# Reordering the weight stream: the c and x stage ahead of the z_b and k stage

**Profile.** The page is one execution under the profiler, slowest core; times in us unless marked ns, Lnnn a source line. Parts: engine busy times, 40 slices in busy tenths (PEclk is TensorE's granted clock), DMA queues, the critical chain, the costliest instruction groups (busy, mean ns, idle before and its releaser), DMA issues.

```text
span 275.5 us, 4161 instructions; the slowest of 8 cores (271.9 to 275.5 us)
## 1 busy us (share of the span) xinstructions
PE 264.3 (96%) x1554; PEld 231.8 (84%) x1554; DVE 224.6 (82%) x264; ACT 212.5 (77%) x349; POOL 0.7 (0%) x6
## 2 busy tenths in 40 slices
PE   7999999999999999999996899999999999999992
PEld 7899999988999999999995678877887788888891
DVE  0631578899969879877699999989969999999973
ACT  2333599999999797789798998179899887776363
POOL 1000000000000000000000000000000000000000
PEclk9999999999999999999999999999999999999997
DMA  6999999999999999999999999356969999997002
GB/s 175 305 313 352 335 350 338 343 343 337 353 340 335 306 328 332 324 335 347 339 352 337 347 339 310 152 168 243 350 241 283 327 285 354 328 346 280 2 0 76
DMA packets 11540, 80.24 MB, mean 291 GB/s; under 512 B 1280, under 2 KB 1536, under 8 KB 2048
## 3 DMA queue, kind: packets, MB, share of 16 engines
q1 hardware_dynamic: 11520, 79.98, 86.0%
HBM read 79.45 MB, written 0.52 MB: 290 GB/s over the span
## 4 chain that ended last, share of the span: by engine, by line
PE 52%; DVE 15%; DMA 13%; ACT 12%; issue 5%; DVEq 0%; SPq 0%; ACTq 0%
PE main L1108 14%; DMA raw<-weights 13%; PE main L1081 10%; PE main L1075 10%; PE main L1076 9%; DVE w_lo L759 9%; ACT w_hi L492 4%; ACT tap_products L479 4%; PE main L1121 2%; PE main L1127 2%; PE main L1120 2%; DVE conv_b L732 2%; ACT conv_b L670 1%; PE main L1149 1%; PE main L1143 1%
## 5 line engine op out<-in xcount | busy, mean ns | idle before, releaser
L759 DVE TENSOR_TENSOR w_lo<-raw,w_hi 128x2048 fp32r<-128x2048 f32 x56 | 126.9, 2284 | 14.8 <-ACT w_hi L492 14.8
L492 ACT ACTIVATE w_hi<-raw 128x2048 fp32r<-128x2048 f32 x56 | 106.0, 1909 | 18.4 <-DMA raw<-weights 10.5
L479 ACT ACTIVATE tap_products<-glu,param 128x128 f32<-128x128 f32 x184 | 57.1, 390 | 0.6 <-DVE conv_b L732 0.6
L1108 PEld LDWEIGHTS main<-u,raw 128*128 128x128 f32 x448 | 56.0, 190 | 1.0
L1108 PE MATMUL main<-u,raw 128*128 128x130 f32 (+1 forms) x448 | 56.5, 284 | 0.0
L1075 PE MATMUL main<-w_hi,u_hi 128*128 128x512 f32 x128 | 52.2, 408 | 0.0
L1076 PE MATMUL main<-w_hi,u_lo 128*128 128x512 f32 x128 | 50.5, 395 | 0.0
L732 DVE TENSOR_TENSOR conv_b<-conv_b,tap_products 128x512 f32<-128x512 f32 x46 | 31.7, 688 | 8.7 <-ACT tap_products L479 4.6
L1081 PE MATMUL main<-w_lo,u_hi 128*128 128x512 f32 x128 | 35.3, 397 | 0.2 <-DVE w_lo L759 0.2
L1081 PEld LDWEIGHTS main<-w_lo,u_hi 128*128 128x128 f32 x128 | 23.7, 188 | 6.9 <-DVE w_lo L759 1.3
L1075 PEld LDWEIGHTS main<-w_hi,u_hi 128*128 128x128 f32 x128 | 24.1, 188 | 4.8
(11 more groups left out here) (174 smaller groups left out, 318.2 us busy)
## 6 DMA issues: line engine op xcount, KB each, us to landing
raw<-weights SPq DMA_DIRECT2D x72, 1024.0 KB, 17.8
mem_cols<-mem_t SPq DMA_DIRECT2D x1, 1024.0 KB, 30.4
mem_rows<-mem SPq DMA_DIRECT2D x1, 1024.0 KB, 27.1
x_and_gains<-x_t SPq DMA_DIRECT2D x1, 640.0 KB, 6.1
x_res<-x_own SPq DMA_DIRECT2D x1, 512.0 KB, 9.8
final_gain<-final_g SPq DMA_DIRECT2D x1, 512.0 KB, 13.2
out<-out_rows SPq DMA_DIRECT2D x1, 320.0 KB, 2.2
out<-out_rows SPq DMA_DIRECT2D x1, 192.0 KB, 2.3
```

The lines of the kernel that those rows point to most:

```text
L479: act.activation(tap_products[:, g % PRODUCT_SLOTS, b, :], window, ACT.Copy, scale=weight).then_inc(tap_multiplied, 1)
L492: act.activation(w_hi[:, m % HI_SLOTS, :], raw[:, n % RAW_SLOTS, :], ACT.Copy).then_inc(hi_done, 1)
L759: dve.tensor_tensor(w_lo[:, n % RAW_SLOTS, :], raw[:, n % RAW_SLOTS, :], w_hi[:, m % HI_SLOTS, :].bitcast(F32), ALU.subtract).then_inc(lo_ ...
L1108: last = pe.matmul(into[:, b, :], raw[:, c % RAW_SLOTS, cols], rows[:, at, first:WIN], start=at == 0 and b == 0, stop=at == KB - 1 and b = ...
```

**Old kernel.**

| | us |
|---|---|
| median of 3 runs | 279.31 |
| lowest, highest | 278.3, 279.48 |
| the profiled execution, its time | 277.25 |
| its span on the slowest core | 275.5 |
| spans of the 8 cores | 271.9 to 275.5 |
| TensorE busy | 264.3 (96%) |
| VectorE busy | 224.6 (82%) |
| ScalarE busy | 212.5 (77%) |
| DMA, mean | 291 GB/s, 80.24 MB |

**Task.**

```python
def reference(x, mem, norm_g, w_in, conv_a_w, w_out_a, conv_b_w, conv_b_b,
              ln_b_g, ln_b_b, w_out_b, mem_norm_g, w_kv, w_out_x, w_o, final_g):
    # SEQ = D_MODEL = 1024, MEM_LEN = 256, 4 heads of 256, one layer, float32
    u = rmsnorm(x, norm_g)
    (b_a, c_a, xin_a, z_a, val_b, gate_b, z_b,
     q_x, z_x, g_a, g_b, g_x) = split(einsum("bsd,de->bse", u, w_in), 12)

    ya = b_a * causal_dwconv(c_a * xin_a, conv_a_w)                # 3 taps
    ya = einsum("bsc,cd->bsd", silu(z_a) * ya, w_out_a)

    yb = val_b * sigmoid(gate_b)
    yb = causal_dwconv(yb, conv_b_w) + conv_b_b                    # 31 taps
    yb = silu(layernorm(yb, ln_b_g, ln_b_b))
    yb = einsum("bsc,cd->bsd", silu(z_b) * yb, w_out_b)

    k, v = split(einsum("bmd,de->bme", rmsnorm(mem, mem_norm_g), w_kv), 2)
    yx = concat over heads of softmax(q k^T / sqrt(256)) v
    yx = einsum("bsc,cd->bsd", silu(z_x) * yx, w_out_x)

    merged = sigmoid(g_a) * ya + sigmoid(g_b) * yb + sigmoid(g_x) * yx
    h = x + einsum("bsd,de->bse", merged, w_o)
    return rmsnorm(h, final_g)
```

**Patch.** The z_a, c_a, x_a and b_a chunks stand directly behind the gate, val and g_a chunks, and the z_b and k chunks behind them, just ahead of q. The columns of memory are loaded behind chunk 22 (before: 10), the rows behind chunk 26 (before: 19). Memory is rounded in two halves near the end of the c and x stage. The gated z_a is turned behind the last x_a chunk and behind the first key part; y_a is formed, rounded and split in the z_b and k stage. The first turn of q stands behind the last q part. The numbers of convolution products by chunk change for g_a (3 to 4), k (8 to 9), c_a and x_a (7 to 6), and the distances by which the two engines split ahead change with the order. The diff, with most unchanged lines left out:

```diff
                 ("gate", 1, 0), ("g_a", 0, 1), ("val", 1, 0), ("g_a", 1, 0),
-                ("gate", 1, 1), ("g_a", 1, 1), ("val", 1, 1), ("z_b", 0, 0)]
-               + [("k", 0, 0), ("z_b", 0, 1), ("k", 0, 1), ("z_b", 1, 0),
-                  ("k", 1, 0), ("z_b", 1, 1), ("k", 1, 1), ("z_a", 0, 0)]
+                ("gate", 1, 1), ("g_a", 1, 1), ("val", 1, 1), ("z_a", 0, 0)]
                + [("c_a", 0, 0), ("z_a", 0, 1), ("x_a", 0, 0), ("z_a", 1, 0),
...
                   ("c_a", 1, 0), ("b_a", 0, 1), ("x_a", 1, 0), ("b_a", 1, 0),
-                  ("c_a", 1, 1), ("b_a", 1, 1), ("x_a", 1, 1)]
+                  ("c_a", 1, 1), ("b_a", 1, 1), ("x_a", 1, 1), ("z_b", 0, 0)]
+               + [("k", 0, 0), ("z_b", 0, 1), ("k", 0, 1), ("z_b", 1, 0),
+                  ("k", 1, 0), ("z_b", 1, 1), ("k", 1, 1)]
                + tiles("q", "v", "z_x") + in_turns("out_a", "g_x")
...
 CONV_FROM = CHUNK_AT["val", 0, 1]
-CHUNK_STEPS = {"gate": (11, 4), "val": (11, 4), "g_a": (3, 0), "z_b": (3, 0), "k": (8, 3), "c_a": (7, 3), "x_a": (7, 3),
+CHUNK_STEPS = {"gate": (11, 4), "val": (11, 4), "g_a": (4, 0), "z_b": (3, 0), "k": (9, 3), "c_a": (6, 3), "x_a": (6, 3),
                "z_a": (2, 0), "b_a": (2, 0), "q": (3, 0), "v": (4, 2)}
...
             sp.dma_start(param[:], params).then_inc(param_loaded, 16)
-            for c in range(3, 11):
+            for c in range(3, 23):
                 load(c)
             sp.dma_start(mem_cols[:], mem_t).then_inc(mem_cols_loaded, 16)
-            for c in range(11, 20):
+            for c in range(23, 27):
                 load(c)
             sp.dma_start(mem_rows[:], mem).then_inc(mem_rows_loaded, 16)
-            for c in range(20, CHUNKS - 8):
+            for c in range(27, CHUNKS - 8):
                 load(c)
...
             def copy_c(j):
-                past(pair_at("c_a", j), 5)
+                past(pair_at("c_a", j), 2)
                 if j >= 1:
...
             gate_pair(3, 2)
-            mem_round(range(KB))
-            row_past("g_a", 1, 1, 3)
+            row_past("g_a", 1, 1, 2)
             gate_a_rows(1)
-            past(pair_at("val", 3), 3)
-            row_past("z_b", 0, 0, 2)
-            row_past("k", 0, 0, 3)
-            row_past("z_b", 0, 1, 3)
-            swish_z_b(0)
-            row_past("k", 0, 1, 4)
-            round_k(0)
-            row_past("z_b", 1, 0, 3)
-            row_past("k", 1, 0, 4)
-            row_past("z_b", 1, 1, 4)
-            swish_z_b(1)
-            row_past("k", 1, 1)
-            round_k(1)
-            row_past("z_a", 0, 0)
+            past(pair_at("val", 3), 1)
+            row_past("z_a", 0, 0, 2)
             copy_c(0)
-            row_past("z_a", 0, 1)
+            row_past("z_a", 0, 1, 2)
             swish_z_a(0)
-            past(pair_at("x_a", 0), 5)
-            row_past("z_a", 1, 0)
+            past(pair_at("x_a", 0), 2)
+            row_past("z_a", 1, 0, 2)
             begin_conv_a(0)
             copy_c(1)
-            row_past("z_a", 1, 1)
+            row_past("z_a", 1, 1, 2)
             swish_z_a(1)
-            past(pair_at("x_a", 1), 5)
-            mem_square()
-            row_past("b_a", 0, 0)
+            past(pair_at("x_a", 1), 2)
+            row_past("b_a", 0, 0, 2)
             begin_conv_a(1)
             copy_c(2)
-            row_past("b_a", 0, 1)
-            past(pair_at("x_a", 2), 5)
-            act.wait_ge(mem_squared, MB)
-            act.activation(mem_rootms, mem_sumsq, ACT.Sqrt, scale=1.0 / D, bias=eps[:]).then_inc(mem_root, 1)
-            row_past("b_a", 1, 0)
+            row_past("b_a", 0, 1, 2)
+            past(pair_at("x_a", 2), 2)
+            row_past("b_a", 1, 0, 2)
             begin_conv_a(2)
             copy_c(3)
-            row_past("b_a", 1, 1)
-            past(pair_at("x_a", 3), 3)
+            mem_round(range(KB // 2))
+            row_past("b_a", 1, 1, 2)
+            mem_round(range(KB // 2, KB))
+            past(pair_at("x_a", 3), 2)
...
+            row_past("z_b", 0, 0, 3)
+            begin_conv_a(3)
+            row_past("k", 0, 0, 3)
+            round_y_a(0)
+            row_past("z_b", 0, 1, 3)
+            swish_z_b(0)
+            row_past("k", 0, 1, 3)
+            round_k(0)
+            round_y_a(1)
+            row_past("z_b", 1, 0, 3)
+            mem_square()
+            row_past("k", 1, 0, 3)
+            row_past("z_b", 1, 1, 3)
+            swish_z_b(1)
+            act.wait_ge(mem_squared, MB)
+            act.activation(mem_rootms, mem_sumsq, ACT.Sqrt, scale=1.0 / D, bias=eps[:]).then_inc(mem_root, 1)
+            row_past("k", 1, 1, 3)
+            round_k(1)
+
             row_past("q", 0, 0, 3)
-            begin_conv_a(3)
-            round_y_a(0)
             copy_q(0)
...
             row_past("q", 1, 0, 3)
-            round_y_a(1)
             copy_q(1)
...
-                if c < CHUNK_AT["k", 0, 0]:
+                if c < CHUNK_AT["z_a", 0, 0]:
                     add_products(products_by(c - 1))
...
             def product_cx(j):
-                past(pair_at("x_a", j), 3)
+                past(pair_at("x_a", j), 2)
                 dve.wait_ge(c_copied, j + 1)
...
             past(pair_at("gate", 3), 1)
-            mem_rest(range(KB))
             row_past("g_a", 1, 1, 2)
-            glu_pair(3, 2)
-            row_past("z_b", 0, 0, 2)
-            row_past("k", 0, 0, 2)
-            row_past("z_b", 0, 1, 2)
-            row_past("k", 0, 1, 3)
-            rest_of_k(0)
-            row_past("z_b", 1, 0, 3)
-            row_past("k", 1, 0, 3)
-            row_past("z_b", 1, 1)
-            row_past("k", 1, 1)
-            rest_of_k(1)
-            row_past("z_a", 0, 0)
-            past(pair_at("c_a", 0), 3)
-            row_past("z_a", 0, 1)
+            glu_pair(3, 1)
+            row_past("z_a", 0, 0, 2)
+            past(pair_at("c_a", 0), 2)
+            row_past("z_a", 0, 1, 2)
             product_cx(0)
-            row_past("z_a", 1, 0)
-            past(pair_at("c_a", 1), 3)
+            row_past("z_a", 1, 0, 2)
+            past(pair_at("c_a", 1), 2)
             conv_a_pair(0)
-            row_past("z_a", 1, 1)
+            row_past("z_a", 1, 1, 2)
             product_cx(1)
-            row_past("b_a", 0, 0)
-            past(pair_at("c_a", 2), 3)
+            row_past("b_a", 0, 0, 2)
+            past(pair_at("c_a", 2), 2)
             conv_a_pair(1)
-            row_past("b_a", 0, 1)
+            row_past("b_a", 0, 1, 2)
             gate_b_rows(0)
             product_cx(2)
-            row_past("b_a", 1, 0)
-            mem_norm()
-            past(pair_at("c_a", 3), 3)
+            row_past("b_a", 1, 0, 2)
+            past(pair_at("c_a", 3), 2)
+            mem_rest(range(KB // 2))
             conv_a_pair(2)
-            row_past("b_a", 1, 1)
+            row_past("b_a", 1, 1, 2)
             gate_b_rows(1)
+            mem_rest(range(KB // 2, KB))
             product_cx(3)
...
+            row_past("z_b", 0, 0, 2)
             y_a_parts(0)
+            conv_a_pair(3)
+            row_past("k", 0, 0, 2)
+            rest_of_y_a(0)
+            y_a_parts(1)
+            row_past("z_b", 0, 1, 2)
+            row_past("k", 0, 1, 3)
+            rest_of_k(0)
+            rest_of_y_a(1)
+            row_past("z_b", 1, 0, 3)
+            row_past("k", 1, 0, 3)
+            row_past("z_b", 1, 1, 3)
+            mem_norm()
+            row_past("k", 1, 1, 3)
+            rest_of_k(1)
             row_past("q", 0, 0, 2)
-            conv_a_pair(3)
-            rest_of_y_a(0)
             row_past("q", 0, 1, 2)
-            y_a_parts(1)
             row_past("q", 1, 0, 2)
-            rest_of_y_a(1)
             row_past("q", 1, 1, 2)
...
             pe.wait_ge(g_a_done, 1)
-            part("z_b", 0, 0)
+            part("z_a", 0, 0)
             pe.wait_ge(gate_done, 3)
-            pe.wait_ge(glu_done, 3)
-            pe.wait_ge(mem_lo_done, KB)
-            key_part(0, 0)
-            part("z_b", 0, 1)
-            key_part(0, 1)
-            pe.wait_ge(g_a_done, 2)
-            part("z_b", 1, 0)
-            pe.wait_ge(gate_done, PAIRS)
-            pe.wait_ge(glu_done, PAIRS)
-            key_part(1, 0)
-            part("z_b", 1, 1)
-            key_part(1, 1)
-            pe.wait_ge(z_b_done, 1)
-            part("z_a", 0, 0)
-
-            pe.wait_ge(k_lo_done, 1)
             whole_pair("c_a", 0)
             part("z_a", 0, 1)
+            pe.wait_ge(glu_done, 3)
             whole_pair("x_a", 0)
-            pe.wait_ge(z_b_done, 2)
+            pe.wait_ge(g_a_done, 2)
             part("z_a", 1, 0)
-            pe.wait_ge(k_lo_done, 2)
+            pe.wait_ge(gate_done, PAIRS)
             whole_pair("c_a", 1)
             part("z_a", 1, 1)
+            pe.wait_ge(glu_done, PAIRS)
             whole_pair("x_a", 1)
...
             part("b_a", 1, 1)
+            pe.wait_ge(cx_done, 2)
+            whole_pair("x_a", 3)
             pe.wait_ge(b_gated, 1)
```

(30 more changed lines are left out.)

**Forecast.** The prediction took TensorE to bound the kernel nearly everywhere. From 279.3 us it took 3.1 off for two removed waits and added 0.6 for the fuller k stage and memory's rounding, giving 276.8 us, range 274.8 to 279.6.

**After the run.** The kernel now needs 1.4% more time.

The changed kernel takes 283.12 us (282.52 to 295.17, 4 runs) against 278.89 us for the kernel before on the same chip (278.3 to 279.48, 4 runs). The ratio is 1.0145, with a 95% interval of 1.0102 to 1.0187; it leaves out the execution of 295.17 us, in which two cores had a mean granted clock of 0.91. The forecast was 276.8 us.

A forecast was written before the change was run, and what follows sets the result against it.

The forecast's parts named there:

- TensorE bounds the kernel in these stages, and its own work stays the same: Before 131.8 us TensorE is busy 38.3 of 38.3 and 33.31 of 33.5 us; every chunk keeps its matmuls.
- The waits of 2.1 us for the turn of the gated z_a and of 1.0 us for the turn of q go: From 131.8 to 165 us, the change removes the causes of both TensorE waits, taking 3.1 us off.
- The k stage gets about 2 us too much for ScalarE and VectorE, mostly absorbed by the chunks split ahead: In the k stage, some 36 us on each helper against about 34 on TensorE; chunks split ahead absorb most excess.
- a part of 0.6 us: One charge of 0.6 us for the fuller k stage and the rounding of memory before the first key part together.
- The rounding of memory right before the first key part costs a part of 0.6 us: Eight roundings, 0.496 us each on ScalarE and 0.478 on VectorE, delay the first key part; 0.6 us shared with k stage.
- The strongest way to the other side: Late rounding of memory and the fuller k stage each hold TensorE about 3 us, giving 282 us; slower had chance 0.14.

**Why the prediction was wrong.**

The main cause has two parts. The change moved the c and x stage, in which weights arrive hardly faster than TensorE uses them, to a place where the stream had little lead, with the 2 MB of memory loaded in that stage as well; and it put the work of y_a and more of the convolution into the z_b and k stage behind it. ScalarE and VectorE were busy only 37.1 and 37.6 of 50.5 us in the first and were full in the second (41.8 and 40.1 of 43.2 us), and TensorE waited for whatever of theirs was due next. Two experiments show it, by the median span of undisturbed cores (mean granted clock at least 0.975), which is 273.6 us for the kernel before and 279.1 for the changed one. When the second halves of six chunks of weights were left out of the loads and nothing else was touched, the changed kernel needed 275.1 us. And when the rows of memory were loaded later, its columns loaded and rounded earlier, and the two matmuls that sum the scale of memory placed later, 277.1 us were left; moving 20 of the 48 convolution products of the z_b and k stage into the c and x stage as well, with no work left out, gave 272.0 us.

- **TensorE bounds the kernel in these stages, and its own work stays the same.** Right: it is busy 265.7 us against 264.3, and a stretch at a lower clock, which lost 1.7 us, is enough for the difference.

- **The waits of 2.1 us for the turn of the gated z_a and of 1.0 us for the turn of q go.** Right, both are gone in the changed kernel. With the memory work moved and the k stage made lighter, the new order ends 1.6 us below the kernel before. That the order is what gives this is not shown, as the old order was not run with its products spread anew.

- **The k stage gets about 2 us too much for ScalarE and VectorE, mostly absorbed by the chunks split ahead.** This is the step that failed. The size of the overload was about right: on a core of the changed kernel whose clock stayed at 1.00, VectorE was busy 36.4 us and ScalarE 36.3 us from the first z_b matmul to the last k matmul, and TensorE 34.7. What was wrong was that the split-ahead would take it. The two engines come into the stage with little split ahead, as ScalarE waited 8.4 us for weights to land between 58 and 120 us and VectorE 12.1 us for ScalarE. They can't make up for this in a stage that fills them. What was charged at a part of 0.6 us still cost 4.4 us of waits for split weights after the work on memory had been moved out of the way, and the lighter stage then gave back 5.1 us.

- **The rounding of memory right before the first key part costs a part of 0.6 us.** Mis-sized: it made TensorE wait 2.7 us on every core. Its own 8 x 0.496 and 8 x 0.478 us were right. But its second half stands in each engine's program behind the split of a chunk that landed at 108.9 us, for which ScalarE had waited 4.0 us. When only the columns of memory were loaded and rounded at their early place again, undisturbed cores went from 279.1 to 277.4 us, and when only the rows of memory were loaded behind chunk 31 instead of 26, also to 277.4.

- **No term for loads.** A missing step. DMA share was 0.99 to 1.00 in all stages to 165 us before and after alike, at some 335 GB/s, which is 3.1 us for a chunk of 1.05 MB; the c and x stage uses a chunk in 51/16 = 3.2 us, so a lead hardly grows in it. Before the change the k stage, at 34/8 = 4.2 us for a chunk, built the lead first: a load issued in the c and x stage landed after 18.2 us, with its chunk due after 28.7, and TensorE lost nothing there. In the changed kernel it landed after 29.7 us. With six half chunks, 3.1 MB, left out of the loads it landed after 19.3 us and the changed kernel went from 279.1 to 275.1 us; the kernel with the loads, the rounding and the scale matmuls moved went from 277.1 to 273.9. The kernel before was not run with these half loads, so how much of the 4.0 us it would have gained too is open. The three slowest cores of the changed kernel were the three on which TensorE waited for a chunk to land.

- **The strongest way to the other side: the rounding and the k stage each hold TensorE for 3 us, 282 us.** This is about what happened, at 283.1 us, with late loads as a route that it didn't name. It was given too little weight: 0.14 for slower.

The gains of the single edits don't add up. The later rows of memory take 1.7 us, its earlier columns 1.7, both 2.3, and the later scale matmuls alone nothing. The first three rest on six cores each, whose spans overlap with those of the changed kernel, so it is the waits that carry this reading: each one taken away lets TensorE reach the next late operand sooner (the wait for the norm of memory, 0.3 to 3.2 us by core, became 4.2, and when that was gone too, the wait for split weights was 4.4).

Three things are open. The lighter k stage was only run on top of those three moves, so its worth on the changed kernel alone isn't known, nor how its 5.1 us divide between a k stage relieved and idle time of the c and x stage used. And no run changed the distances by which ScalarE and VectorE split ahead. The change cut them in the c and x stage from 3 to 5 chunks to 2; before it ScalarE also waited there for loads, 5.7 us from 93.5 to 142, but for chunks further ahead. With late loads a longer distance can't be used, but where the loads had come earlier it may have given back a part of the loss.

**What to carry to other kernels.**

When stages are reordered under a fixed total, draw two balances along the new order: bytes landed against bytes used, and work done against work due for each helper engine. A stage that builds a lead has to stand ahead of one that uses it up, and work moved into a stage is paid for by what the helpers had left there, not by its average share. An in-order engine that waits for a late load holds everything behind it in its program, so work with a deadline goes ahead of the split of a chunk that may be late. When a wait taken away comes back at the next operand with the time hardly changed, stop chasing waits and move work.

**What the runs showed of the hardware.**

**After the same wait the clock fell on six cores of eight.** TensorE waited 2.7 us in front of the first key part on every core of the changed kernel. Core 0 was idle for 1.2, 1.2, 0.2 and 2.7 us within 13 us; then, in the first key part, the granted clock was 0.80, 0.50 and 0.85 in three stretches of 2 us:

```profile
117.00:119.00 2.00, 1.94 (x13) 1.97 (x14) 2.00 (x2) 2.00 (x2) 0.00 (x0) 0.80 1.03 365
119.00:121.00 2.00, 2.00 (x12) 2.00 (x11) 2.00 (x6) 2.00 (x5) 0.00 (x0) 0.50 1.03 332
121.00:123.00 2.00, 2.00 (x16) 2.00 (x16) 1.93 (x2) 1.89 (x4) 0.00 (x0) 0.85 1.00 303
```

0.50 is the 1.2 GHz level. The three stretches lost 0.4 + 1.0 + 0.3 = 1.7 us of full clock. Core 1 waited for no chunk and kept 1.00 in this part (first line below); core 3 waited for no chunk either, and its clock was 0.50 from 113 to 119 us (second and third line, two of the three stretches):

```profile
119.00:121.00 2.00, 2.00 (x11) 1.65 (x10) 2.00 (x6) 2.00 (x6) 0.00 (x0) 1.00 0.99 311
113.00:115.00 2.00, 1.73 (x8) 1.76 (x9) 2.00 (x2) 2.00 (x2) 0.00 (x0) 0.50 1.00 336
115.00:117.00 2.00, 2.00 (x11) 2.00 (x11) 2.00 (x6) 2.00 (x4) 0.00 (x0) 0.50 1.03 340
```

So the waits for chunks don't decide it: cores 0, 2, 3, 4, 5 and 7 fell to 0.50, cores 1 and 6 did not, and nothing in these runs shows what tells them apart. Nor does the fall add its whole price to the span. On cores 1 and 6 TensorE waited 3.2 and 3.1 us for the norm of memory (mem_diag) later on, on the six others 0.3 to 1.6 us; core 3, which lost 3 us of full clock, ended at 277.1 us, and core 1 at 276.7.

The Trainium skill ("TensorE: Matmul & The Clock Gate", Part 1: The HAM clock gate) says that the throttled clock is the default and that activity releases it; the fall behind the wait and the return while the key part ran agree on six cores, and the other two show no fall.

**A third clock of 0.81.** On the chips of the experiments 46 of the 72 cores in the profiles of the nine variants had a granted clock of 0.81 in the stretches from 20 to 160 us and 1.00 from 200 us on; two more pairs ran at 1.00 up to 140 us and at 0.81 from 160 us on. The same page of the Trainium skill, in the same part, tells of a peak-current limiter that takes a whole die to 13/16 of the clock, 81.2%, once three of its cores run dense matmuls. The value agrees. The scope doesn't: in the profile of the kernel with the loads, the rounding and the scale matmuls moved cores 0, 1, 4 and 5 had mean clocks of 0.989 to 1.000 and cores 2, 3, 6 and 7 of 0.892 to 0.895, two of each die, so here it held pairs of cores.

**At that clock such changes don't show.** The times of all nine variants there were 294.1 to 294.8 us against 294.1 to 294.3 for the kernel before. On the 46 cores that ran at 0.81 up to 160 us, TensorE waited for nothing from 20 to 215 us, in any of the nine profiles, while on the other cores of these profiles it waited 0.9 to 6.2 us: where TensorE is slower, ScalarE and VectorE are in time, and next to nothing that the order does to them shows.
